# A kernel's memory map shifted by 480 bytes and padded, so that the tiles of the large matrix products begin at multiples of 64 bytes

## The chip, the cores and the metric

The kernel runs on one core of one Trainium2 chip. The metric is the device time of one execution in microseconds. An execution is timed from outside; a profiled execution gives besides a span, from its first to its last instruction.

## What is computed

One inference step of a decoder layer, in fp32, for a prompt of 1024 tokens (with 16 meta tokens ahead of it) and 8 running sequences with one new token each. Cut to what matters:

```python
q_g, k_g, v_g, r_g, lr_g, q_a, k_a, v_a, gate_a, gate_b = split(layer_norm(x) @ w_in)     # 1024 x 6672
y_g = gla_output(gated_linear_attention(q_g, k_g, v_g, log_a), r_g)                        # 4 heads, chunks
o_a = sliding_window_attention(q_a, k_a, v_a, rel_bias, sinks)                             # 16 heads, window 128
h1 = layer_norm(ALPHA * h + (sigmoid(gate_a) * y_g + sigmoid(gate_b) * o_a) @ w_out)       # 1024 x 1024
expert = two of 32, chosen by a router                                                     # tokens in blocks of 128
f = (silu(x @ w_gate[e]) * (x @ w_up[e])) @ w_down[e]                                      # 1024 x 512, twice; 512 x 1024
y = layer_norm(ALPHA * h1 + f)
```

## The kernel before

The tokens and the 8 samples fill nine blocks of 128 rows. Five engine programs, written by hand with semaphores, run through these stages; the order on every engine is the order of the text.

**Projections** (`project`, L2000 to L2002, about 15 to 320 us). For each of 20 groups of 128 output columns (`nd` units) and three triples of blocks, PE accumulates over 8 slices of the model dimension. The stationary operand is a weight tile `wn[...]` (128x128 of a 128x8x128 tile), the moving one a 128x384 slice of the transposed input `xa_hi` or `xa_lo`. One `lr` unit of each triple uses `wl` instead of `wn`.

**Attention** (`step` under `for g in range(G)`, about 333 to 970 us). 4 groups of heads times nine blocks. In each step two wide products of 512 columns (`wide`, called with banks 2 and 3) use the transposed block as the stationary operand and a weight slot `w_hi`, `w_lo` (three slots w0, w1, w2) as the moving one. The transposed block comes from `hT_hl`, two buffers loaded by POOL's queue; in the very first step of all, block 0 of group 0, it is `xa_hi` and `xa_lo`, still in memory. In the first step of each group the second product is made in two halves of 256 columns. Between the two products PE does scores, transposes and other small fp32 matmuls.

**Output product** (`o_product`, about 1029 to 1185 us): stationary `mT_hi`, `mT_lo`, moving `wo_hi`, `wo_lo`, 512 columns, followed by routing.

**Experts** (`up` and `down` in `m_step`, about 1240 to 1825 us): 32 blocks of 128 rows. Stationary `xT_hi`, `xT_lo`, `hT_hi`, `hT_lo`, moving `wm_hi`, `wm_lo`, 512 columns, 72 such matmuls a block. SP loads 6 MB of fp32 weights into `raw` for each block, ACT makes the high part (L1322) and DVE the low part (L1829). A final stage weighs and adds.

All large products are made by three matmuls each, from a high and a low part of both operands in the type fp32r, so that each streams its columns once:

```python
pe.matmul(out, x_hi, w_hi_, start=start, stop=False)          # L1960
pe.matmul(out, x_hi, w_lo_, start=False, stop=False)          # L1961
return pe.matmul(out, x_lo, w_hi_, start=False, stop=stop)    # L1962
```

The second argument of `pe.matmul` is the stationary operand, the third the moving one. In the projections the weights are stationary, L2000 to L2002, in the same pattern.

**The memory map.** Tensors are taken from a stack in the order of the text (`sb(stack, name, shape)`, L104 and after); the first one begins at byte 16,512 of a partition and each next one at the next multiple of 32 bytes. The `ExitStack`s s0, sW, sC, sD, sE and sF are closed again, so that the stages lie on top of each other: `w2_hi`, `wo_hi`, `xw` and `ya` all begin where `xa_hi` begins. Two pads exist already: `padW1` puts `w2_lo` where `xa_lo` begins, and `padW2` puts `braw` where `wn3` begins. A slice of the contraction moves the address by a multiple of 512 bytes in every one of these tiles (512 and 2048 in most, 1536 in xa). Start addresses worked out by adding up the sizes, modulo 512 bytes:

| tile | role | before | after |
|---|---|---|---|
| wn | stationary, projections | 256 | 0 |
| wl | stationary, projections (lr) | 160 | 128 |
| xa_hi, xa_lo | moving, projections; stationary, block 0 | 32 | 0 |
| hT_hl | stationary, attention | 256 | 0 |
| w0, w1, w2 (hi, lo) | moving, attention | 32 | 0 |
| mT_hi, mT_lo | stationary, output | 320 | 0 |
| wo_hi, wo_lo | moving, output | 32 | 0 |
| xT, hT (hi, lo) | stationary, experts | 96 | 64 |
| wm_hi, wm_lo | moving, experts | 96 | 64 |
| nraw, braw | loaded weights, projections and attention | 256 | 0 |
| raw | loaded weights, experts | 96 | 64 |
| kd, At | stationary, small fp32 products | 416 | 160 |
| vr, nd | moving or both, small fp32 products | 32 | 0 |

Of the kernel before, what the change touches and what calls it, by code (L numbers as in the profile page):

```python
# [36 lines left out]
P = 128  # L37
# [35 lines left out]
def build(nc, A, R):  # L73
# [24 lines left out]
    def sb(stack, name, shape, dt=F32):  # L98
        return stack.enter_context(nc.sbuf_tensor(name, shape, dt))

    both = ctx
# [21 lines left out]
    tok = sb(both, "tok", [P, NB])  # L123


    sB = ExitStack()
    xa_hi = sb(sB, "xa_hi", [P, 3, KC, T3], F32R)
    xa_lo = sb(sB, "xa_lo", [P, 3, KC, T3], F32R)
    s0 = ExitStack()
# [8 lines left out]
    relw = sb(s0, "relw", [32, HEADS, P])  # L138
    brow = sb(s0, "brow", [P, HEADS, LROW])
    prime = sb(s0, "prime", [16, 8])  # L140

    wn34 = [[sb(s0, f"wn{u}{i}", [P, KC, P], F32R) for i in range(2)] for u in (3, 4)]
    wn = [[sb(s0, f"wn{u}{i}", [P, KC, P], F32R) for i in range(2)] for u in range(3)] + wn34
# [8 lines left out]
    sW = ExitStack()  # L152
# [22 lines left out]
    w0_lo = sb(sW, "w0_lo", [P, KC, 512], F32R)  # L175
    w1_hi = sb(sW, "w1_hi", [P, KC, 512], F32R)
    w1_lo = sb(sW, "w1_lo", [P, KC, 512], F32R)
    padW2 = sb(sW, "padW2", [P, 184])
    braw = sb(sW, "braw", [P, 2, KC, 256])
    hT_hl = [sb(sW, f"hT_hl{s}", [P, 2, D], F32R) for s in range(2)]  # L180
    sink = sb(sW, "sink", [P, HEADS])
# [30 lines left out]
    sC = ExitStack()  # L212
# [28 lines left out]
    qks = sb(sS, "qks", [NS, G, NS])  # L241
    sS.close()
    hh = [sb(sC, f"hh{s}", [P, D]) for s in range(2)]
    mT_hi = [sb(sC, f"mT_hi{s}", [P, D], F32R) for s in range(2)]
    mT_lo = [sb(sC, f"mT_lo{s}", [P, D], F32R) for s in range(2)]
    h1T = sb(sC, "h1T", [P, D])
# [2123 lines left out]
```

## Time and profile before

| | |
|---|---|
| time, median of 3 runs | 1898.94 us (1898.0 to 1904.72) |
| span of the profiled execution | 1895.5 us, 28837 instructions; the page shows no other time of it |
| busy: PE, DVE, ACT, POOL | 1733.8 us (91%), 1219.9 (64%), 884.8 (47%), 309.4 (16%) |
| mean granted TensorE clock | 0.949 of 2.4 GHz |
| HBM read, written | 354.83 MB, 78.55 MB |

PE is the matmul side of TensorE, and its matmuls are pipelined: the page's duration of one reaches well into the next, so the busy time tells whether PE had work, and the distance between two starts tells what a matmul costs. The clock is given as a share of the full level of 2.4 GHz, the other level being half of it.

### The profile page before, as it was taken

How to read it: one execution, taken by the hardware profiler on the slowest of the kernel's cores; microseconds unless marked ns; L12 is line 12 of the kernel's file. 1: busy time of each engine (PE TensorE's matmuls, PEld its weight loads, DVE VectorE, ACT ScalarE, POOL GpSimd, SP SyncE). 2: the span in 40 equal slices, each digit the busy share in tenths (PEclk: the TensorE clock that was granted, in tenths of full speed). 3: DMA queues.
4: the chain of work that ended last, by engine and by line, in shares of the span. 5: the costliest groups of instructions: out<-in, count | busy, mean ns of one | idle time of the engine just before them, and what ended most of it. 6: DMA issues, size and time to landing. Idle time of an engine off the chain costs nothing.

```text
span 1895.5 us, 28837 instructions
## 1 busy us (share of the span) xinstructions
PE 1733.8 (91%) x9030; PEld 1463.8 (77%) x9030; DVE 1219.9 (64%) x1692; ACT 884.8 (47%) x1449; POOL 309.4 (16%) x391
## 2 busy tenths in 40 slices
PE   4899999899899999999999899379999999999955
PEld 4889999788788778878867687268888888888832
DVE  6411110478768767776773433968898898898817
ACT  4322221344444434444431122247777777777723
POOL 3200000122322132232220111010010010010025
PEclk9889999899999999999997899589999999999978
DMA  6379521433443442343359325389999999999854
GB/s 209 108 236 285 166 79 49 150 103 108 149 127 94 136 154 90 128 143 122 99 189 316 117 109 199 107 302 401 413 414 412 416 414 411 415 415 410 326 214 191
DMA packets 183314, 422.92 MB, mean 223 GB/s; under 512 B 24976, under 2 KB 123168, under 8 KB 158424
## 3 DMA queue, kind: packets, MB, share of 16 engines
q1 hardware_dynamic: 129776, 321.93, 46.0%
q0 software_dynamic: 20048, 69.06, 10.4%
q10 hardware_dynamic: 33408, 30.94, 4.7%
q8 instruction: 40, 0.66, 0.1%
q14 instruction: 42, 0.34, 0.1%
HBM read 354.83 MB, written 78.55 MB: 229 GB/s over the span
## 4 chain that ended last, share of the span: by engine, by line
PE 82%; issue 5%; DVE 5%; DMA 3%; POOL 2%; ACT 1%; POOLq 0%; SPq 0%; ACTq 0%; DVEq 0%
PE PS L1960 18%; PE PS L1961 18%; PE PS L1962 18%; PE PS L2000 4%; PE PS L2001 4%; PE PS L2002 4%; PE PS L2265 2%; PE PS L2058 2%; DMA hT_hl<-hl_dram 2%; PE PS L2103 1%; PE PS L2102 1%; PE PS L2133 1%; PE PS L2143 1%; PE PS L2084 1%; POOL hn L902 1%
## 5 line engine op out<-in xcount | busy, mean ns | idle before, releaser
L1829 DVE TENSOR_TENSOR wm_lo<-raw,wm_hi 128x2048 fp32r<-128x2048 f32 x192 | 434.2, 2289 | 71.0 <-ACT wm_hi L1322 66.2
L1322 ACT CAST wm_hi<-raw 128x2048 fp32r<-128x2048 f32 x192 | 363.4, 1912 | 74.8 <-PE PS L1962 45.4
L1960 PE MATMUL PS<-w_hi,hT_hl 128*128 128x512 f32 (+1 forms) x584 | 233.4, 400 | 14.8 <-DMA hT_hl<-hl_dram 9.1
L1961 PE MATMUL PS<-w_lo,hT_hl 128*128 128x512 f32 (+1 forms) x584 | 227.8, 390 | 0.0
L1962 PE MATMUL PS<-w_hi,hT_hl 128*128 128x512 f32 (+1 forms) x584 | 227.2, 389 | 0.0
L1960 PE MATMUL PS<-wm_hi,xT_hi 128*128 128x512 f32 x512 | 203.9, 398 | 2.9 <-DVE xT_lo L1891 2.9
L1962 PE MATMUL PS<-wm_hi,xT_lo 128*128 128x512 f32 x512 | 201.0, 393 | 0.0
L1961 PE MATMUL PS<-wm_lo,xT_hi 128*128 128x512 f32 x512 | 200.7, 392 | 0.0
L2000 PE MATMUL PS<-xa_hi,wn 128*128 128x384 f32 x480 | 163.1, 340 | 0.2 <-ACT ev L1080 0.2
L2002 PE MATMUL PS<-xa_hi,wn 128*128 128x384 f32 x480 | 162.4, 338 | 0.0
L2001 PE MATMUL PS<-xa_lo,wn 128*128 128x384 f32 x480 | 162.4, 338 | 0.0
L1960 PEld LDWEIGHTS PS<-w_hi,hT_hl 128*128 128x128 f32 x584 | 111.1, 190 | 38.5 <-issue 16.1
L1962 PEld LDWEIGHTS PS<-w_hi,hT_hl 128*128 128x128 f32 x584 | 111.2, 190 | 25.0
L1961 PEld LDWEIGHTS PS<-w_lo,hT_hl 128*128 128x128 f32 x584 | 111.3, 191 | 21.8
L1428 DVE TENSOR_TENSOR wn<-nraw,wn 128x1024 fp32r<-128x1024 f32 x20 | 25.1, 1253 | 159.3 <-ACT wn L1061 159.3
L1609 DVE RECIPROCAL Rt<-Et 128x512 f32<-128x512 f32 x36 | 120.7, 3352 | 3.2
L1217 ACT ACTIVATE Sc<-Sc,nmx 128x256 f32<-128x256 f32 (+1 forms) x144 | 69.9, 487 | 109.6 <-DVE nmx L1582 65.7
L1960 PEld LDWEIGHTS PS<-wm_hi,xT_hi 128*128 128x128 f32 x512 | 97.3, 190 | 22.8 <-DVE xT_lo L1891 2.8
L1962 PEld LDWEIGHTS PS<-wm_hi,xT_lo 128*128 128x128 f32 x512 | 97.0, 189 | 20.9
L1961 PEld LDWEIGHTS PS<-wm_lo,xT_hi 128*128 128x128 f32 x512 | 97.0, 189 | 19.5
L1960 PE MATMUL PS<-wm_hi,hT_hi 128*128 128x512 f32 x256 | 103.1, 403 | 4.5 <-DVE hT_lo L1909 4.5
L1002 POOL CAST xi<-idx_all 128x1 uint32 (+1 forms) x33 | 20.3, 615 | 507.9 <-PE PS L2265 462.6
(344 smaller groups left out, 3394.4 us busy)
## 6 DMA issues: line engine op xcount, KB each, us to landing
raw<-in_w_gate SPq DMA_DIRECT2D x64, 1024.0 KB, 6.8
raw<-in_w_up SPq DMA_DIRECT2D x64, 1024.0 KB, 7.3
raw<-in_w_down SPq DMA_DIRECT2D x64, 1024.0 KB, 8.4
hT_hl<-hl_dram POOLq DMA_DIRECT2D x70, 512.0 KB, 5.3
braw<-in_w_in SPq DMA_DIRECT2D x16, 1024.0 KB, 6.1
obuf_dram<-yb ACTq DMA_DIRECT2D x32, 512.0 KB, 8.3
nd_dram<-ev ACTq DMA_DIRECT2D x72, 192.0 KB, 2.1
nd<-nd_dram SPq DMA_DIRECT2D x36, 384.0 KB, 3.8
```

The costliest lines, as they stand in the source:

```text
L1217: act.activation(Sc[:, h, lo:], Sc[:, h, lo:], ACT.Exp, bias=nmx[:, h:h + 1], accum_out=su[:, h:h + 1])
L1322: act.copy(wm_hi[:, j], raw[:, j]).then_inc(m_hi[j // 4], 1)
L1609: dve.reciprocal(Rt[:], Et[:, 1:3]).then_inc(b_R, 1)
L1829: dve.tensor_tensor(wm_lo[:, j], raw[:, j], BF(wm_hi[:, j]), ALU.subtract).then_inc(m_lo[j // 4], 1)
L1960: pe.matmul(out, x_hi, w_hi_, start=start, stop=False)
L1961: pe.matmul(out, x_hi, w_lo_, start=False, stop=False)
L1962: return pe.matmul(out, x_lo, w_hi_, start=False, stop=stop)
L2000: pe.matmul(out, hi[:, k], xa_hi[:, tc, k], start=(k == 0), stop=False)
L2001: pe.matmul(out, hi[:, k], xa_lo[:, tc, k], start=False, stop=False)
L2002: last = pe.matmul(out, lo[:, k], xa_hi[:, tc, k], start=False, stop=(k == KC - 1))
L2058: last = pe.matmul(PS[:, half, k0:k0 + P], nd[s][r, 2 + c, :], ka[keys][r, :], start=True, stop=True)
L2265: last = pe.transpose(PS[:, bank + k // 4, (k % 4) * P:(k % 4 + 1) * P], parts[:, k], ident[:])
```

## The change

Three new tensors that nobody reads or writes are put into the memory map, and one is made larger: `pad0` of 480 bytes ahead of `xa_hi` moves everything after it, `padW3` of 288 bytes moves the tiles of the projections from `wn3` on, `padW2` grows by 288 bytes and moves `braw`, `hT_hl` and the small attention tiles by as much, and `padC` of 224 bytes moves `mT_hi`, `mT_lo` and `h1T`. No instruction changes.

```diff
     tok = sb(both, "tok", [P, NB])
 
 
+    pad0 = sb(both, "pad0", [P, 120])
+
     sB = ExitStack()
     xa_hi = sb(sB, "xa_hi", [P, 3, KC, T3], F32R)
@@
     prime = sb(s0, "prime", [16, 8])
+    padW3 = sb(s0, "padW3", [P, 72])
 
     wn34 = [[sb(s0, f"wn{u}{i}", [P, KC, P], F32R) for i in range(2)] for u in (3, 4)]
@@
     w1_lo = sb(sW, "w1_lo", [P, KC, 512], F32R)
-    padW2 = sb(sW, "padW2", [P, 184])
+    padW2 = sb(sW, "padW2", [P, 256])
     braw = sb(sW, "braw", [P, 2, KC, 256])
@@
     hh = [sb(sC, f"hh{s}", [P, D]) for s in range(2)]
+    padC = sb(sC, "padC", [P, 56])
     mT_hi = [sb(sC, f"mT_hi{s}", [P, D], F32R) for s in range(2)]
```

## Rows read from the trace of the kernel before

**Rows 1.** The page: rate of all DMA in 40 slices; the chain that ended last, by engine.

```profile
GB/s 209 108 236 285 166 79 49 150 103 108 149 127 94 136 154 90 128 143 122 99 189 316 117 109 199 107 302 401 413 414 412 416 414 411 415 415 410 326 214 191
...
PE 82%; issue 5%; DVE 5%; DMA 3%; POOL 2%; ACT 1%; POOLq 0%; SPq 0%; ACTq 0%; DVEq 0%
PE PS L1960 18%; PE PS L1961 18%; PE PS L1962 18%; PE PS L2000 4%; PE PS L2001 4%; PE PS L2002 4%; PE PS L2265 2%; PE PS L2058 2%; DMA hT_hl<-hl_dram 2%; PE PS L2103 1%; PE PS L2102 1%; PE PS L2133 1%; PE PS L2143 1%; PE PS L2084 1%; POOL hn L902 1%
```

**Rows 2.** Stretches: busy PE, PEld, DVE, ACT, POOL; clock, DMA share, GB/s.

```profile
110.00:300.00 190.00, 189.77 (x1043) 186.69 (x1043) 27.63 (x20) 46.50 (x67) 0.00 (x0) 0.98 0.63 190
365.00:970.00 605.00, 587.95 (x3405) 486.70 (x3404) 453.52 (x963) 264.96 (x841) 158.32 (x249) 0.99 0.38 122
1250.00:1790.00 540.00, 537.58 (x2537) 450.13 (x2536) 479.24 (x272) 425.05 (x303) 48.15 (x60) 1.00 1.00 405
```

**Rows 3.** Timeline of PE, an attention step (start us, duration); 21 rows between.

```profile
702.51 0.39 PE L1961 MATMUL PS<-w_lo,hT_hl 128*128 128x512 f32 x1
...
707.64 0.39 PE L1962 MATMUL PS<-w_hi,hT_hl 128*128 128x512 f32 x1
```

**Rows 4.** Timeline of PE, the output product; 20 rows between.

```profile
1080.07 0.40 PE L1962 MATMUL PS<-wo_hi,mT_lo 128*128 128x512 f32 x1
...
1084.97 0.40 PE L1962 MATMUL PS<-wo_hi,mT_lo 128*128 128x512 f32 x1
```

**Rows 5.** Timeline of PE, the projections; 15 rows between.

```profile
230.06 0.34 PE L2000 MATMUL PS<-xa_hi,wn 128*128 128x384 f32 x1
...
232.88 0.34 PE L2001 MATMUL PS<-xa_lo,wn 128*128 128x384 f32 x1
```

**Rows 6.** Timeline of PE, half products of a group's first attention step; 42 rows between.

```profile
505.49 0.28 PE L1960 MATMUL PS<-w_hi,hT_hl 128*128 128x256 f32 x1
...
510.50 0.28 PE L1961 MATMUL PS<-w_lo,hT_hl 128*128 128x256 f32 x1
```

**Rows 7.** Timeline of PE, the experts; 11 rows between.

```profile
1499.96 0.39 PE L1960 MATMUL PS<-wm_hi,xT_hi 128*128 128x512 f32 x1
...
1502.68 0.39 PE L1960 MATMUL PS<-wm_hi,xT_hi 128*128 128x512 f32 x1
```

**Rows 8.** Timeline of PE, attention block 0: 12 rows, then 29 rows between.

```profile
336.25 0.39 PE L1961 MATMUL PS<-w_lo,xa_hi 128*128 128x512 f32 x1
...
339.20 0.39 PE L1962 MATMUL PS<-w_hi,xa_lo 128*128 128x512 f32 x1
...
353.10 0.28 PE L1961 MATMUL PS<-w_lo,xa_hi 128*128 128x256 f32 x1
...
356.69 0.28 PE L1961 MATMUL PS<-w_lo,xa_hi 128*128 128x256 f32 x1
```

**Rows 9.** Groups of instructions, shapes kept apart: the first matmul of each kind.

```profile
L1960 PE MATMUL PS<-w_hi,hT_hl 128*128 128x512 f32 x536 | 219.7, 410 | 14.8 <-DMA hT_hl<-hl_dram 9.1 <-issue 5.6
L1960 PE MATMUL PS<-wm_hi,xT_hi 128*128 128x512 f32 x512 | 203.9, 398 | 2.9 <-DVE xT_lo L1891 2.9
L2000 PE MATMUL PS<-xa_hi,wn 128*128 128x384 f32 x480 | 163.1, 340 | 0.2 <-ACT ev L1080 0.2
L1960 PE MATMUL PS<-wm_hi,hT_hi 128*128 128x512 f32 x256 | 103.1, 403 | 4.5 <-DVE hT_lo L1909 4.5
L1960 PE MATMUL PS<-wo_hi,mT_hi 128*128 128x512 f32 x144 | 59.1, 410 | 0.0
L1960 PE MATMUL PS<-w_hi,hT_hl 128*128 128x256 f32 x48 | 13.7, 285 | 0.0
```

**Rows 10.** Timeline of PE, an lr unit of the projections; 5 rows between.

```profile
117.44 0.34 PE L2002 MATMUL PS<-xa_hi,wl 128*128 128x384 f32 x1
...
118.49 0.34 PE L2002 MATMUL PS<-xa_hi,wl 128*128 128x384 f32 x1
```

**Rows 11.** Groups of instructions: DVE's low parts, experts and projections.

```profile
L1829 DVE TENSOR_TENSOR wm_lo<-raw,wm_hi 128x2048 fp32r<-128x2048 f32 x192 | 434.2, 2289 | 71.0 <-ACT wm_hi L1322 66.2 <-POOL xi L1002 3.4
L1428 DVE TENSOR_TENSOR wn<-nraw,wn 128x1024 fp32r<-128x1024 f32 x20 | 25.1, 1253 | 159.3 <-ACT wn L1061 159.3
```

## The prediction, before the result was known

> **What bounds the kernel now.** I read the page first, then the stretches, then the matrix engine's timeline at single-instruction grain. The chain that ended last is 82% PE, and its longest links are the large products of L1960 to L1962 and L2000 to L2002 [rows 1]. The reader should see in the stretches that PE leaves almost nothing idle in the three long stages: 189.8 of 190 us in the projections, 588 of 605 us in the attention stage, 537.6 of 540 us in the experts, each at a granted clock of 0.98 to 1.00 [rows 2]. DVE is second in the experts with 479 of 540 us, and the DMA share there is 1.00 at 405 GB/s [rows 2], with slices of up to 416 GB/s [rows 1]. So a nanosecond saved per large matmul is a nanosecond of the kernel in the first two stages; in the experts two other resources stand close behind.
>
> Busy time doesn't price a matmul here, because the durations overlap: a 512-column one is shown as 398 to 410 ns, yet the next starts after 230. What counts is the distance from start to start. At the full level of 2.4 GHz one column per cycle would be 213.3 ns for 512 columns, 160.0 for 384, 106.7 for 256. The timeline shows this instead:
> - attention, 512 columns: 22 steps in 5.13 us, **233.2 ns** [rows 3]
> - output product, 512 columns: 21 steps in 4.90 us, **233.3 ns** [rows 4]
> - projections, 384 columns: 16 steps in 2.82 us, **176.2 ns** [rows 5]
> - attention, 256 columns: 43 steps in 5.01 us, **116.5 ns** [rows 6]
> - experts, 512 columns: 12 steps in 2.72 us, **226.7 ns** [rows 7]
> - attention, block 0, 512 columns: 13 steps in 2.95 us, **226.9 ns**, and 256 columns: 30 steps in 3.59 us, **119.7 ns** [rows 8]
>
> The same shape on the same code thus costs 233.2 ns in an ordinary block of the attention stage and 226.9 in its block 0. The moving tile is the same (w_hi and w_lo at 32 modulo 512); what differs is the stationary tile, hT_hl at 256 modulo 512 in one case and xa_hi at 32 in the other. In the experts both tiles lie at 96 modulo 512 and the figure is again 226.7, with DVE, ACT and the DMA queues all loaded, so the traffic of the others isn't what separates 227 from 233. Sorting by the address of the stationary tile minus that of the moving one: distance 0 modulo 512 gives 13.4 ns over the bare columns at 512 and 13.0 at 256, a constant; distance 224 or 288 gives 19.9 at 512, 16.2 at 384 and 9.8 at 256, growing with the columns.
>
> **The change, part by part.** No instruction is added, removed or reordered, no wait and no DMA issue; four pads move addresses. Queues, semaphores and the overlaying of one stage's tiles on another's stay as they were (braw still begins where wn3 does). The edits with one answer, the pads themselves, cost nothing: at most 768 bytes more of a partition are taken in any stage, and nobody reads them.
>
> What the moves do to the large products is that the distance becomes 0 modulo 512 in the projections (wn 256 to 0, xa 32 to 0), the attention stage (hT_hl 256 to 0, w 32 to 0) and the output product (mT 320 to 0, wo 32 to 0). In the experts both sides move together, 96 to 64, and the distance was 0 already. My working theory is that the distance decides, so the first three take the price of the distance-0 rows. The terms:
> - Projections: 480 matmuls on each of three lines [rows 9] is 1,440. The target at 384 columns isn't in the trace; as the excess at distance 0 was 13.0 and 13.4 at 256 and 512, I take 160.0 + 13.3 = 173.3 ns. 1,440 x (176.2 - 173.3) = 4.2 us gained. Bounds: nothing gained, or all of the 16.2 ns (23.3 us).
> - Attention, 512 columns: 3 x 536 = 1,608 [rows 9], x (233.2 - 226.8) = 10.3 us gained. Bounds: nothing, or 19.9 ns each (32.0 us).
> - Attention, 256 columns: 3 x 48 = 144 [rows 9], x (116.5 - 119.7) = 0.5 us **lost**. Bounds: 0.5 lost, or 1.4 gained.
> - Output product: 3 x 144 = 432 [rows 9], x (233.3 - 226.8) = 2.8 us gained. Bounds: nothing, or 20.0 ns each (8.6 us).
> - Experts: 3 x (512 + 256) = 2,304 [rows 9], distance unchanged: 0. Bounds: 6.4 ns lost each (14.7 us), or 13.4 gained (30.9 us).
> - The 72 matmuls with wl: distance 128 before and after, 0. Six matmuls at 117.44 to 118.49 us take 175 ns each [rows 10].
> - Small fp32 matmuls (kd, At, ka and va lie at 32 modulo 64 afterwards while vr and nd lie at 0): if the 3.2 ns of the 256-column case held for six in each of 36 steps, 0.7 us either way; I take 0.
> - DVE and ACT: DVE's low parts read and write both kinds of offset now. 128x2048 at offsets 96 takes 2289 ns, 128x1024 at offsets of 0 modulo 64 takes 1253 [rows 11]; twice the shorter is 2506, more than the longer, so an offset of 32 shows no price there. 0, on engines that wait for PE anyway; were PE's cover gone, DVE's 479 of 540 us in the experts would be next.
>
> Sum: 4.2 + 10.3 - 0.5 + 2.8 = 16.8 us. All of it lies on PE's path: where PE finishes a step earlier, what is late next in the attention stage is DVE (453 of 605 us busy), with far more room than the 0.3 us per step that is asked for. The profiled span is 1895.5 us; the page gives no other time of that execution, and the median of the three timed runs, 1898.9, is 3.4 above it. 1895.5 - 16.8 is a span of 1878.7, and against the median 1898.9 - 16.8 = **1882 us**. This case's own range, from half the attention gain without the projections to a slightly larger gain everywhere, is 1876 to 1892.
>
> Block 0 and an ordinary block differ by 6.3 ns although both load stationary tiles and stream moving ones alike [rows 3, 8]. The Trainium skill, SBUF — State Buffer, section "Who interferes with whom", gives TensorE two independent SBUF read ports, one for the moving operand and one for LDWEIGHTS, and says that PE never waits on anyone. By that rule alone the distance between the two tiles could not matter, and the sum would be 0, that is 1899 us.
>
> **The rivals.**
> - **Nothing changes** (the changed distance isn't the cause; a higher address bit or the order of the tiles is). For it: 224 and 288 are the only other distances at 512 columns, and wl at distance 128 costs 175 ns [rows 10], hardly below the 176.2 of wn [rows 5], so not every nearness helps. Against it: the 6.3 ns between block 0 and the rest. 1899 us. The rule of two independent ports in the Trainium skill, SBUF — State Buffer, would make it so.
> - **Alignment itself pays.** Every moving tile of the trace lies at 32 modulo 64, so none of these rows shows an aligned one; if the excess comes from reads that begin off a 64-byte boundary, it goes altogether. Projections 23.3, attention 32.0 and 1.4, output 8.6: 65.3 us, 1834. The experts could add up to 30.9, but at a DMA share of 1.00 and 405 GB/s against the best slice of 416 they may add little; a quarter of it gives 1826 us. Against it: aligning the stationary tile alone didn't help, 256 modulo 512 is the slower one. The Trainium skill, TensorE: Matmul & The Clock Gate, section "Back-to-back issue gap", has columns / 2.4 GHz plus about 2.5 ns; as an estimate by that page the first three stages would gain some 56 us, which makes 1842 us, and no row here at 512 columns comes that close.
> - **Slower: a stationary tile at 0 modulo 64 is what costs.** All the rows at 233 ns have the stationary tile at 0 modulo 64, all those at 227 have it at 32. If that decides, projections, attention and output stay as they are, and the experts, whose xT and hT move from 96 to 64, rise from 226.7 to 233.1: 2,304 x 6.4 = 14.7 us, 1914 us. It decides once one expert step costs over 227 ns, since the experts are PE-bound. Against it: wl lies at 32 modulo 64 and still costs 175, not 173.3 [rows 10].
>
> **How the numbers follow.** Distance 0.50 (1882), nothing 0.17 (1899), alignment itself 0.19 (1826), slower 0.14 (1914). A measurement of this kernel can tell about 0.5% from no change, 9.5 us. Faster by more: 0.47 of the first case and all of the third, 0.66. Within: 0.03 and 0.17, 0.20. Slower: 0.14. The range leaves out the slower case and the far tail of the aligned one: 1824 to 1904.
>
> **What would show it.** In the profile after: start-to-start distance of 226.7 ns in an ordinary attention block and in the output product, 173.3 in the projections, 120 for the 256-column ones, 226.7 unchanged in the experts. The prediction is wrong if the attention stage keeps 233 (nothing changes), if any 512-column step falls below 225 (alignment itself), or if the experts rise to 233 (slower). PE idle appearing in the attention stage before DVE results would mean that the step isn't PE-bound once it is shorter.

## The result and the profile after

The change gains 0.44%: the median of 20 runs is 1891.18 us against 1899.8 for 20 runs of the kernel before on the same chip, a ratio of 0.9956 with a 95% interval of 0.9941 to 0.9970, that is 8.4 us (5.7 to 11.2). The forecast was 1882 us and 16.8 us, so the sign came out, and so did the shorter step behind it, but the size was off by half. The profiled span is 1894.3 us, only 1.2 below the 1895.5 of before; one pair of profiles doesn't show the gain, and a later section says why.

Code lines are four higher than before (L1960 is now L1964, L2000 now L2004). First the start-to-start distances, as in [rows 3 to 8]. Timeline of PE in an ordinary attention step, from the first matmul of a 512-column product (3 rows shown, then one after 7 left out, and one after 12):

```profile
697.86 0.48 PE L1964 MATMUL PS<-w_hi,hT_hl 128*128 128x512 f32 x1
698.17 0.40 PE L1965 MATMUL PS<-w_lo,hT_hl 128*128 128x512 f32 x1
698.41 0.40 PE L1966 MATMUL PS<-w_hi,hT_hl 128*128 128x512 f32 x1
...
700.26 0.39 PE L1965 MATMUL PS<-w_lo,hT_hl 128*128 128x512 f32 x1
...
703.21 0.39 PE L1966 MATMUL PS<-w_hi,hT_hl 128*128 128x512 f32 x1
```

From 700.26 to 703.21 there are 13 steps in 2.95 us, 226.9 ns: the forecast rate, where [rows 3] had 233.2. But the ten steps before take 2.40 us. Over all undisturbed products of the stage (a product here is the run of 24 matmuls that fills one result) the median steps by position are 314, 234, 233, 236, 224, 231, 235, 228, 232, 230 ns, and 227 only from the eleventh on. At distance 224 the steps were 315, 231, 231, 236, 234, 231, 235, 233, 234, 231 and went on so, 233.2 on average. Over positions two to ten the change thus saves 13 ns in all (2083 against 2096), and only the 13 steps behind them save 6.7 each (226.7 against 233.4). The mean without the first step is 228.4, not 226.8.

The output product (24 rows between), the projections (16 between), the half products (37 between) and the experts (12 between):

```profile
1079.41 0.39 PE L1964 MATMUL PS<-wo_hi,mT_hi 128*128 128x512 f32 x1
...
1085.07 0.39 PE L1965 MATMUL PS<-wo_lo,mT_hi 128*128 128x512 f32 x1
...
229.87 0.33 PE L2004 MATMUL PS<-xa_hi,wn 128*128 128x384 f32 x1
...
232.81 0.33 PE L2006 MATMUL PS<-xa_hi,wn 128*128 128x384 f32 x1
...
503.51 0.28 PE L1964 MATMUL PS<-w_hi,hT_hl 128*128 128x256 f32 x1
...
508.07 0.28 PE L1966 MATMUL PS<-w_hi,hT_hl 128*128 128x256 f32 x1
...
1499.79 0.39 PE L1965 MATMUL PS<-wm_lo,xT_hi 128*128 128x512 f32 x1
...
1502.74 0.39 PE L1966 MATMUL PS<-wm_hi,xT_lo 128*128 128x512 f32 x1
```

That is 25 steps of 226.4 ns (233.3 in [rows 4]), 17 of 173 (176.2 in [rows 5]), 38 of 120.0 (116.5 in [rows 6]) and 13 of 226.9 (226.7 in [rows 7]). Every settled rate is the forecast one. Groups of PE's instructions by form, answering [rows 9]:

```profile
L1964 PE MATMUL PS<-w_hi,hT_hl 128*128 128x512 f32 x536 | 217.8, 406 | 17.5 <-DMA hT_hl<-hl_dram 11.0 <-issue 6.4
L2004 PE MATMUL PS<-xa_hi,wn 128*128 128x384 f32 x480 | 161.3, 336 | 0.0
L1964 PE MATMUL PS<-w_hi,hT_hl 128*128 128x256 f32 x48 | 13.8, 288 | 0.0
```

The counts are unchanged. What the reader is to see is the last column of the first row: PE sat idle 17.5 us ahead of L1964 instead of 14.8 ahead of L1960, and 11.0 instead of 9.1 of it wait for the hT_hl load. A faster PE arrives earlier at a load that doesn't come earlier. The stretches, answering [rows 2]:

```profile
110.00:300.00 190.00, 190.00 (x1067) 186.67 (x1066) 28.25 (x20) 46.98 (x68) 0.00 (x0) 0.98 0.64 192
365.00:970.00 605.00, 584.60 (x3424) 488.33 (x3423) 457.39 (x967) 264.74 (x845) 155.69 (x244) 0.99 0.40 126
970.00:1250.00 280.00, 219.95 (x1083) 176.38 (x1081) 134.49 (x262) 57.53 (x73) 32.43 (x25) 0.77 0.51 180
1250.00:1790.00 540.00, 537.53 (x2540) 451.28 (x2539) 479.89 (x273) 425.19 (x303) 48.05 (x60) 1.00 0.99 405
```

In the same 190 us of the projections PE now starts 1067 matmuls, not 1043. In the third stretch, which the change was not to touch, the granted clock is 0.77, and it was 0.80 in the same stretch of before. Counted from the first matmul, PE is 4.6 us ahead of before at the end of the projections and 7.7 at the end of the attention stage, and then loses 6.2 of it in 40 us of state update, where stretches at a granted clock of one half, 1.2 GHz, take 27.3 us instead of 13.6. Unequal stretches of this kind stand in every pair of profiles, on either side.

### The profile page after: what moved, and what is told of

Same layout as the page of the kernel before. It is cut to its first block, busy times and chain, and to the rows that moved or that the text cites. A ratio compares the mean times of both kernels' runs of the same rounds, so it can differ in the third digit from the quotient of the medians.

```text
span 1894.3 us, 28837 instructions
## 1 busy us (share of the span) xinstructions
PE 1728.7 (91%) x9030; PEld 1464.7 (77%) x9030; DVE 1220.3 (64%) x1692; ACT 883.2 (47%) x1449; POOL 309.2 (16%) x391
## 3 DMA queue, kind: packets, MB, share of 16 engines
q0 software_dynamic: 20048, 69.06, 10.3%
## 4 chain that ended last, share of the span: by engine, by line
PE 82%; issue 5%; DVE 5%; DMA 4%; POOL 2%; ACT 1%; POOLq 0%; SPq 0%; DVEq 0%; ACTq 0%
PE PS L1964 18%; PE PS L1966 18%; PE PS L1965 18%; PE PS L2004 4%; PE PS L2006 4%; PE PS L2005 4%; PE PS L2269 2%; PE PS L2062 2%; DMA hT_hl<-hl_dram 2%; PE PS L2107 1%; PE PS L2106 1%; PE PS L2147 1%; PE PS L2137 1%; PE PS L2088 1%; POOL hn L906 1%
## 5 line engine op out<-in xcount | busy, mean ns | idle before, releaser
L1964 PE MATMUL PS<-w_hi,hT_hl 128*128 128x512 f32 (+1 forms) x584 | 231.6, 397 | 17.5 <-DMA hT_hl<-hl_dram 11.0
L1964 PE MATMUL PS<-wm_hi,xT_hi 128*128 128x512 f32 x512 | 203.7, 398 | 3.0 <-DVE xT_lo L1895 3.0
L2004 PE MATMUL PS<-xa_hi,wn 128*128 128x384 f32 x480 | 161.3, 336 | 0.0
L1964 PEld LDWEIGHTS PS<-w_hi,hT_hl 128*128 128x128 f32 x584 | 111.5, 191 | 38.8 <-issue 19.1
L1964 PEld LDWEIGHTS PS<-wm_hi,xT_hi 128*128 128x128 f32 x512 | 97.3, 190 | 22.9 <-DVE xT_lo L1895 2.8
L1964 PE MATMUL PS<-wm_hi,hT_hi 128*128 128x512 f32 x256 | 103.4, 404 | 4.5 <-DVE hT_lo L1913 4.5
```

Source lines behind the costliest of these rows:

```text
L2004: pe.matmul(out, hi[:, k], xa_hi[:, tc, k], start=(k == 0), stop=False)
```

## The experiments

Sixteen kernels. All ratios are against runs of the kernel before on the same chip, made together with them (its medians there were 1894.9 to 1897.6 us). Three quantities, in us, are worked out from the starts in each trace: the start of the attention stage counted from the first matmul ("projections end"); the sum of steps of the 512-column matmuls from the second product of the first attention step to the second product of the last (35 of the 36 steps); and what the small matmuls and the waits take there besides ("other", without the 26 to 27 us of the 256-column ones). None of the three is free of stretches at half clock.

| kernel | distance: projections, attention | median us | ratio, 95% interval | projections end | 512-column sum | other |
|---|---|---|---|---|---|---|
| before | 224, 224 | | | 318.2 | 386.2 | 201.1 |
| before again (f4) | 224, 224 | 1895.9 | 0.9986 (0.9970 to 1.0001) | 318.7 | 388.9 | 204.1 |
| the change | 0, 0 | 1891.2 | 0.9956 (0.9941 to 0.9970) | 313.6 | 379.3 | 204.9 |
| e1, distance alone | 0, 0 | 1896.1 | 1.0017 (0.9997 to 1.0037) | 320.4 | 379.4 | 205.1 |
| e7, e1 with nraw back | 0, 0 | 1895.2 | 0.9977 (0.9956 to 0.9997) | 315.7 | 381.2 | 205.9 |
| e8, the change with nraw at 32 | 0, 0 | 1889.4 | 0.9955 (0.9933 to 0.9978) | 315.1 | 378.4 | 204.8 |
| e2, the 480 bytes alone | 224, 224 | 1899.2 | 1.0024 (1.0009 to 1.0039) | 315.4 | 384.2 | 201.7 |
| e11, projections alone | 0, 224 | 1900.4 | 1.0017 (0.9998 to 1.0036) | 320.2 | 386.1 | 201.7 |
| f3, e11 with nraw back | 0, 224 | 1892.7 | 0.9976 (0.9962 to 0.9991) | 314.8 | 384.2 | 200.4 |
| e12, attention alone | 224, 0 | 1898.0 | 1.0006 (0.9989 to 1.0024) | 318.3 | 381.4 | 207.1 |
| f1, attention alone, all aligned | 224, 0 | 1892.6 | 0.9976 (0.9961 to 0.9991) | 315.2 | 381.0 | 202.9 |
| e5, before, few loads | 224, 224 | 1885.6 | 0.9932 (0.9907 to 0.9957) | 315.3 | 380.5 | 184.5 |
| e6, the change, few loads | 0, 0 | 1871.1 | 0.9870 (0.9835 to 0.9905) | 314.4 | 374.4 | 184.7 |
| f2, e12, few loads | 224, 0 | 1875.5 | 0.9876 (0.9855 to 0.9897) | 315.9 | 374.4 | 184.7 |
| e9, before, early loads | 224, 224 | 1886.6 | 0.9948 (0.9931 to 0.9965) | 318.6 | 388.7 | 186.3 |
| e10, the change, early loads | 0, 0 | 1879.7 | 0.9912 (0.9894 to 0.9930) | 313.6 | 384.6 | 190.4 |

**Is it the distance?** The 480 bytes taken out and the other pads kept (e1), or the 480 bytes alone (e2):

```diff
-    pad0 = sb(both, "pad0", [P, 120])        # e1, against the changed kernel
```

```diff
+    pad0 = sb(both, "pad0", [P, 120])        # e2, against the kernel before
```

> The stationary tiles wn, hT_hl and mT are moved to 32 modulo 512, where the moving tiles xa, w and wo lie already, and nothing else is shifted: the distance is 0 modulo 512, no large tile of these stages is at a multiple of 64. Distance theory: settled start-to-start times of 227 ns (512 columns), 173 (384) and 120 (256), and 0.994 to 0.998 of the time of the kernel before, as the change itself. Alignment theory (both tiles must be at 0 modulo 64): 233, 176 and 116.5 ns and no difference in time.

> Only the shift of the whole memory by 480 bytes, without the three other pads: the moving tiles lie at 0 modulo 512, the stationary ones of the first three stages at 224 or 288, so the distances are those of before. Distance theory: 233, 176 and 116.5 ns as before and a ratio of 0.998 to 1.002. Alignment of the moving tile as the cause: 227 and 173 ns and a ratio of 0.994 to 0.998.

The steps follow the distance and not the alignment. With stationary and moving tiles both at 32 modulo 64 (e1) they settle at 227, 173.3 and 120 ns; with the moving tiles at 0 modulo 512 and distance 224 (e2) the attention and output steps stay at 233.2. The 384-column steps of e2 settle at 173.3 too, which was to be the mark of the alignment account; a later section shows that the kernel before can run at that rate as well. The times don't follow the steps: e1 gains nothing, and e2, at 1.0024, lies above the range expected for it.

**Which distances are cheap?** Two kernels with other pads gave each stage a distance of its own, each run once, for its profile.

> One look at five other distances of stationary minus moving tile, modulo 512: projections 32, attention 64, output product 128, experts' up 256, experts' down 32. If the distance counts modulo 64, attention, output and up show 227 ns and projections and down the dearer rate (176 ns at 384 columns, 233 at 512). If it counts modulo 512 all five show the dearer rate. If the excess is graded with the distance, values between.

> One look at five more distances modulo 512: projections 256, attention 384, output product 32, up 64, down 448. Modulo 64: projections 173 ns, attention, up and down 227, output 233. Modulo 512: all at the dearer rate.

| distance modulo 512 | 0 | 32 | 64 | 128 | 224, 288 | 256 | 384 | 448 |
|---|---|---|---|---|---|---|---|---|
| 512 columns, mean ns | 227.2 to 228.4 | 232.8, 233.2 | 233.3 | 232.5 | 233.2 | 227.7 | 232.6 | 229.3 |

Timeline of PE in an attention step at distance 384 (e4; 13 rows between), 14 steps of 232.1 ns:

```profile
699.68 0.39 PE L1965 MATMUL PS<-w_hi,hT_hl 128*128 128x512 f32 x1
...
702.93 0.40 PE L1967 MATMUL PS<-w_hi,hT_hl 128*128 128x512 f32 x1
```

Neither expected pattern came: not every multiple of 64 is cheap, and not 0 alone. 0 and 256 are cheap, 32, 64, 128, 224, 288 and 384 are not, and 448 lies between. On these eight values the mark is a distance of 0 modulo 256, not the multiples of 64 to which the change moved its tiles. At 384 columns 0, 32 and 256 all gave 173.3. The experts, whose distance the change left at 0, show that the steps are paid in time: from the first expert matmul to the last they take 596.7 us before, 600.6 in e3 (down at 32) and 607.8 in e4 (up at 64, down at 448). The steps alone would add 3.9 us in e3 (768 matmuls of 232.8 instead of 227.8 ns) and 9.8 in e4. Both kernels ran once only, in 1903.8 and 1913.6 us.

**Why does e1 gain nothing? First, the projections.** In e1 PE stands still once, near 170 us (about 153 us after the first matmul, as the expectations count). PE's weight load behind that gap in the timeline of e1, and SP's queue at that time (first store of xa to hl_dram, first load of nraw behind the 18 stores) before, after, and in e1, and what ACT's next cast of nraw waited for in the three:

```profile
172.20 0.19 PEld L2002 LDWEIGHTS PS<-xa_hi,wn 128*128 128x128 f32 x1 [3.74 <-ACT ev L1084]
```

```profile
121.98 1.92 SPq L635 DMA_DIRECT2D hl_dram<-xa_hi  x1
...
160.03 5.33 SPq L576 DMA_DIRECT2D nraw<-in_w_in  x3
...
166.93 1.05 ACT L1061 CAST wn<-nraw 128x1024 fp32r<-128x1024 f32 x1 [10.40 <-DMA nraw<-in_w_in]
```

```profile
122.81 1.91 SPq L639 DMA_DIRECT2D hl_dram<-xa_hi  x1
...
158.08 4.97 SPq L580 DMA_DIRECT2D nraw<-in_w_in  x3
...
164.56 1.05 ACT L1065 CAST wn<-nraw 128x1024 fp32r<-128x1024 f32 x1 [8.90 <-DMA nraw<-in_w_in]
```

```profile
123.00 1.65 SPq L637 DMA_DIRECT2D hl_dram<-xa_hi  x1
...
163.73 4.99 SPq L578 DMA_DIRECT2D nraw<-in_w_in  x3
...
170.72 1.04 ACT L1063 CAST wn<-nraw 128x1024 fp32r<-128x1024 f32 x1 [13.91 <-DMA nraw<-in_w_in]
```

The next weights queue behind 18 stores of xa on SP. From the first store to the load behind them SP takes 38.0 us before, 35.3 after, where xa lies at 0 modulo 512 instead of 32, and 40.7 in e1; PE asks for the weights at 168.5 us (172.20 - 3.74) and waits. The wait costs more than itself. Busy PE, PEld, DVE, ACT, POOL; clock, DMA share, GB/s of e1 right behind it:

```profile
173.20:176.60 3.40, 3.40 (x12) 3.40 (x11) 0.85 (x1) 1.52 (x2) 0.00 (x0) 0.50 1.10 348
```

For 3.4 us the granted clock is 0.50, 1.2 GHz, and a step takes 320 ns, which costs some 1.6 us more (an estimate from 320 against 173.3 ns). e3, e4 and e11, the other kernels with a wait of 4.0 to 4.8 us there, have such a stretch behind it too, and none of the rest has one at that place. I took nraw for the cause: its 256 KB loads take 5.4 us in e1 and 4.7 before and after, and in e1 it lies at 32 modulo 64. Two kernels tested that. e7 puts nraw back at 256 modulo 512, and e8 moves it to 32 in the changed kernel:

```diff
+    padN = sb(s0, "padN", [P, 56])           # e7, against e1; e8: [P, 8], and 8 again ahead of ev
     nraw = [sb(s0, f"nraw{i}", [P, KC, P]) for i in range(3)]
```

> The distance-only kernel, all tiles of the large products at 32 modulo 64 bytes as before, but nraw back at 256 modulo 512. Theory (the distance gives the gain, and nraw at 32 modulo 64 bytes took it away again in the kernel that had the distances alone): nraw's 256 KB loads take 4.7 us again instead of 5.4, the gap of 3.8 us at about 153 us is gone, the spacings stay at 227, 173.3 and 120 ns, and the ratio is 0.994 to 0.998, like that of the change. Rival (the moving tiles have to lie at 0 modulo 64 for a gain in time): the ratio stays at 1.000 to 1.003 with or without the gap.

> The changed kernel with nraw alone moved to 32 modulo 64 bytes. Theory (nraw's address slows its loads and opens the gap): nraw's 256 KB loads take 5.3 to 5.5 us, a gap of some 4 us stands at about 153 us, and the ratio to the kernel before is 0.998 to 1.001. Rival (nraw's address doesn't matter): loads 4.7 us, no gap, ratio 0.994 to 0.997.

The theory was half right. e7 has loads of 4.7 us, stores of 38.0 us, a longest step there of 1.3 us (3.8 in e1) and a ratio of 0.9977. In e8 the loads did slow down to 5.2 us, but there was no gap, the stores took 35.4 us and the ratio stayed at 0.9955. Over all profiles the 18 stores took 37.7 to 38.1 us with xa at 32 modulo 512 and nraw at 256 (eight), 34.9 to 35.6 with xa at 0 wherever nraw lies (six), and 40.6 to 40.7 with xa at 32 and nraw at 32, 64 or 288 (four). The stores go with the address of xa, and with nraw's where xa lies at 32; xa lay at no other address, so whether 0 modulo 64 would do isn't shown. The two shorter times leave a gap of 1.3 us at most; behind 40.6 us the shorter projections are lost again in one wait and the half clock that follows it. f3 and e11 show it with the projections alone:

```diff
+    padW3 = sb(s0, "padW3", [P, 72])         # e11 and f3; padW2 256, and 56 ahead of hT_hl
+    padN = sb(s0, "padN", [P, 56])           # f3 alone
```

> The kernel before with the distance of the projections alone at 0 modulo 512 (wn at 32, xa at 32); the attention stage stays at 224, the output product at 288. Theory (the 176.7 ns of the projections before are one of two states at distance 224, and other executions run at 173.3 there already): the projections show 173.3 ns, but the time gains 0 to 3 us only, ratio 0.998 to 1.001. Rival (the term of 4.2 us holds in every execution): ratio 0.996 to 0.998.

> The kernel before with the distance of the projections alone at 0 and nraw back at 256 modulo 512. Theory (the gap of 4 us at 152 us after the stores to hl_dram took the gain of the projections away): the stores take 38.0 us instead of 40.6, the gap is 0.5 to 1.3 us, the projections end 2 to 3 us earlier than in the profile before, ratio 0.998 to 1.000. Rival (the distance gives no time in the projections at all): ratio 1.001 to 1.003 as without moving nraw back.

e11 has the gap (a step of 4.1 us, stores 40.6) and 1.0017; in f3 the longest step there is 0.6 us and the ratio 0.9976, a little better than its theory. e11's ratio is above both of its ranges, neither of which had counted the gap.

**The projections' rate before is one of two.** e5, whose code and addresses in the projections are those of before, shows this (17 rows between):

```profile
229.74 0.34 PE L2002 MATMUL PS<-xa_lo,wn 128*128 128x384 f32 x1
...
232.86 0.34 PE L2002 MATMUL PS<-xa_lo,wn 128*128 128x384 f32 x1
```

18 steps of 173.3 ns at distance 224, and the projections end 2.9 us earlier than in the execution of [rows 5]. Of the eight profiles at distance 224 four run mostly at 176.7 (before, e9, e12, f4) and four mostly at 173.3 (e2, e5, f1, f2); all ten at another distance (0, 32 or 256) run at 173.3. Each of the eight changes its rate on the way at least once, and from 95 us on every change stands right behind a longer step or stretch: at about 100 us, behind the half clock that ends near 117, at 143 or at 169 us. In between the rate holds. So the 4.2 us of [rows 5] were the upper end of what this term is worth.

**Second, the attention stage: does the wait for hT_hl swallow the gain?** e5, e6 and f2 load hT_hl for the first two blocks only, so that no load can be late; most blocks use a stale tile:

```diff
-                if not (isinstance(n, int) and n == G * NB - 1):
-                    hT_load((b + 1) % NB if isinstance(b, int) else b + 1, 1 - s, n + 1)
+        hT_load(1, 1, 1)                      # ahead of the loops
+        hT_load(2, 0, 1)
```

> The kernel before with hT_hl loaded only for the first two blocks that need it; the other 68 of 70 loads are left out, so most attention blocks use a stale stationary tile. Theory (part of the gain is given back in waits for the hT_hl loads ahead of the wide product): no wait on hT_hl is left, PE's other time in the attention steps falls from 201 to about 190 us, and the time is 9 to 15 us below the kernel before, ratio 0.992 to 0.995. Rival (the loads cost PE nothing): ratio 0.998 to 1.001.

> The changed kernel with hT_hl loaded only for the first two blocks that need it, the other 68 of 70 loads left out. Theory (part of the gain is given back in waits for the hT_hl loads): the waits are gone here too, so the difference to the kernel before without loads is the full 11 to 12 us (projections 4, attention 6.4, output 1), ratio 0.985 to 0.990 to the kernel before. Rival (nothing is given back there): the difference to the kernel before without loads stays at about 8 us, as with loads.

> The kernel before with the distance of the attention stage alone at 0 (tiles at 32) and hT_hl loaded for the first two blocks only, the other 68 of 70 loads left out, so most blocks use a stale stationary tile. Theory (the waits for hT_hl swallow the gain of the attention stage): without them the gain appears, 5 to 7 us below the kernel before without loads (0.9932), ratio 0.989 to 0.991. Rival (the distance gives no time there in any case): ratio 0.992 to 0.995.

Here the waits are out of the account. Without the loads the stage's other time is 184.5, 184.7 and 184.7 us, so the small matmuls, whose tiles moved as well, cost the same; the 512-column sum falls from 380.5 to 374.4 in both kernels with distance 0, and the ratios are 0.9932, 0.9870 and 0.9876: the attention distance alone is worth 0.56%, 10.6 us, with no wait behind it. The two intervals leave some 6 us of doubt on either side, and the trace accounts for 5.2 to 5.4 (6.1 to 6.2 of the 512-column steps, less 0.8 to 0.9 for those of 256). e5 and e6 came out in the ranges of their theories, f2 below its own (0.989 to 0.991), and nothing in its profile says why. With the loads, the seven profiles at distances that are not 0 (before, f4, e2, e3, e4, e11, f3) have 200.4 to 204.1 us of other time, mean 201.7, and the six at distance 0 (the change, e1, e7, e8, e12, f1) 202.9 to 207.1, mean 205.1. Some 3.4 us go back, and idle time of PE is most of it: ahead of the wide products it rises from 15.2 to 17.7 us on average, in the whole stretch from 17.5 to 20.7. The two ranges overlap, so a single pair of profiles wouldn't show it. Waits of PE in the attention stage (line, what for, us in total, times, longest), the two longest each for e12 and f2, which differ by the loads alone:

```profile
PE PS L1961 <- DMA hT_hl<-hl_dram: 10.3, 6, 2.8
PE PS L1961 <- issue: 9.4, 9, 2.4
```

```profile
PE PS L2071 <- issue: 4.6, 1, 4.6
PE PS L2086 <- issue: 2.0, 6, 0.6
```

These waits, too, cost more than themselves. Behind the first step of the stage, the thirteen profiles with the loads in place have 10.2 to 20.5 us at half clock, and all but two of these stretches begin within 3 us of a wait of 1.5 us or more (before: waits end at 516.6, 639.3, 676.4 and 832.8 us, half clock begins at 516.8, 639.6, 677.2 and 834.2); a wait at 479.0 has none. e5, e6 and f2 have neither such waits nor half clock there. That accounts for the 512-column sum of e5, 5.7 us below that of before at the same distance.

The attention distance with the loads in place, once with the tiles at 32 (e12), once with everything moved by 480 bytes (f1):

```diff
+    padH = sb(sW, "padH", [P, 72])           # e12; f1: pad0 of 120 and padH of 8
     hT_hl = [sb(sW, f"hT_hl{s}", [P, 2, D], F32R) for s in range(2)]
```

> The kernel before with the distance of the attention stage alone at 0 modulo 512 (hT_hl at 32, w at 32). Theory (most of the measured gain is the attention stage's): 227 ns there with the start of each product dearer, attention steps 0.2 us shorter, ratio 0.995 to 0.998. The projections, whose code and addresses are those of before, may show 176.7 or 173.3 ns. Rival (the gain needs the alignment or the projections): ratio 0.999 to 1.002.

> Everything moved by 480 bytes, and hT_hl by 32 more, so that the attention stage has distance 0 with both tiles at 0 modulo 512, while the projections keep distance 224 and the output product 288. Theory (aligned tiles leave the DMA side fast enough for the attention gain to be realised): stores to hl_dram 35.4 us in all, hT_hl loads 5.3 to 5.5 us, ratio 0.995 to 0.998. Rival (the attention gain is lost in the hT_hl waits whatever the alignment): ratio 0.999 to 1.003, as with the distance of the attention stage alone at 32.

e12 missed: its 512-column sum is 4.8 us shorter than in the profile before, and its other time 6.0 longer, ratio 1.0006. f1 gained as expected, 0.9976. In its profile the projections ran at 173.3 ns and in e12's at 176.7, which is 3.1 us, and its other time is 4.2 us shorter; its hT_hl loads were no faster (5.8 us, 5.7 in e12), so the alignment of that tile isn't shown to be the reason.

**A version with the loads issued earlier.** The load for the block after next goes onto POOL's queue right behind the `rr` operation of the step that has just used the buffer, ahead of that step's tail, instead of at the start of the next step:

```diff
                 pool.tensor_tensor(rr[:], rr[:], gn[:], ALU.mult).then_inc(b_rg, 1)
+                if not (isinstance(n, int) and n >= G * NB - 2):
+                    hT_load((b + 2) % NB if isinstance(b, int) else b + 2, s, n + 2)
```

> The kernel before, with each hT_hl load issued earlier on POOL: right behind the rr operation of the step that has just used the buffer, instead of at the start of the next step. Theory (PE waits there because the load is issued late on POOL): most of the wait on hT_hl in the first product goes, PE's other time in the attention steps falls from 201 to about 190 us, and the ratio is 0.992 to 0.996. Rival (the load is late because of the DMA engines, not of its issue): ratio 0.998 to 1.001, the wait on hT_hl stays near 9 us.

> The changed kernel with the same earlier issue of the hT_hl loads. Theory (the change gives back 2 to 4 us in waits for hT_hl): the ratio to the kernel before is 0.985 to 0.990, and the difference to the kernel before with early loads is 9 to 12 us, over the change's own 8. Rival: the difference stays at 8 us or less.

Waits of PE in the attention stage, e9 and then e10:

```profile
PE PS L2086 <- issue: 9.3, 4, 3.2
```

```profile
PE PS L2090 <- issue: 12.2, 6, 4.0
```

No wait for hT_hl is left in either. Both are faster than what they were made from, and e10, at 1879.7 us and 0.9912, beats both kernels of this case. Its ratio misses the expected 0.985 to 0.990: a new wait stands at the transposes of Sc, in the steps behind a group's first (probably because no earlier wait lets the other engines catch up; no run tests that), and it is again longer for the faster PE (12.2 against 9.3). Behind the stage's first step e10 is at half clock for 13.7 us and e9 for 3.4. The difference between e10 and e9 is 0.36%, 6.9 us, the change's own 8 or less as its rival had it; the intervals leave some 5 us on either side, so the 9 to 12 of the theory aren't excluded.

**The kernel before once more.**

> The kernel before, unchanged, as a run of its own. Ratio 0.998 to 1.002. Its projections run either at 176.7 ns as in the first profile or at 173.3 as in the kernel before without loads; either tells how often the rate comes, and the span differs by no more than 4 us from 1895.5.

The ratio is 0.9986, and the span of its profile 1905.2 us, 9.7 above that of before and outside what was expected. The projections end 0.5 us later, the attention stage 5.6, the state update 2.6 more, at other stretches of half clock. A pair of profiles of this kernel can't show 8 us, and an identical program, timed as a kernel of its own, can come out 0.14% off.

## Why the prediction was right or wrong

**What bounds the kernel, and the distance.** Right in the main. PE's step is what counts, and it follows the distance between the two operands' addresses: a single pad of 288 bytes ahead of hT_hl (e12) takes the attention stage's settled step from 233 to 227 ns with the same code. The Trainium skill, SBUF — State Buffer, section "Who interferes with whom", calls the two read ports of PE independent. By that the distance would cost nothing; the measured 6 ns decide against it for this pair of tiles, though no run shows where in the chip they arise. That the distance has to be 0 modulo 512 was too narrow: 256 does as well. And "a nanosecond saved per large matmul is a nanosecond of the kernel" didn't hold in the first two stages, as the waits below show.

**Projections, 4.2 us.** The profile paid 4.6. The 176.2 read off 16 steps was really 176.7. But the price before is 176.7 or 173.3 by the execution, and I had one. Over the six profiles with the code and addresses of before in this stage (before, f4, e9, e12, e5, f2) it ends at 317.5 on average, over the three with those of the change (the change, e6, e10) at 313.9: 3.6 us.

**Attention, 512 columns, 10.3 us.** This is the step that failed, a term mis-sized. I multiplied 1,608 matmuls by a settled difference of 6.4 ns. But a product of 24 begins with ten steps that are hardly cheaper than before. Counted in e5 and f2, which differ in this distance alone, the 67 first steps cost the same (21.3 and 21.2 us), the 1,474 inner ones fall from 343.8 to 336.6 us, 4.8 ns each, and the 67 last ones rise from 21.2 to 22.1: the term is 6.3 us. The row that would have told it was in the trace: block 0 and the experts start in the same way, and I read only their settled part. The mean over the profiles with loads falls from 385.9 to 380.1, 5.8 us.

**What is late next.** I named DVE and its room of 453 of 605 us. It was the hT_hl load, a transfer that waits for POOL's queue, and it was already in [rows 9] with 9.1 us. It took back 3.4 us of the 11.3 that the other terms leave. The second failed step, then, is that a wait already visible on the bounding engine was priced as if it stayed the same length.

**Attention, 256 columns, 0.5 us lost.** Right: 120.0 ns, and the sum rises by about 0.6.

**Output product, 2.8 us.** A product of 48 falls from 11.28 to 11.00 us, so nine give 2.5. In the profile the stage gained 0.6, because a stretch at half clock fell on the last product (12.51 us, 11.28 before).

**Experts, 0.** Right, with the stationary tile at 64. The slower rival fell with it.

The terms as measured: 3.6 + 5.8 - 0.6 - 3.4 + 2.5 = 7.9 us, against 8.4 timed. The sum is good to some 3 us at best, as the differences between identical programs show.

**An unpriced part.** The pads themselves were costed at nothing. For the instructions that is true, but they move DMA targets and sources: with xa at 0 modulo 512 its 18 stores finish 2.7 us sooner, and the shorter projections stay fed. They do so with stores of 38.0 us as well (e7, f3), but not with those of 40.6 in e1, e3, e4 and e11, where a pad had moved nraw. That the change didn't fall into this was luck as far as the prediction goes.

**The rivals.** "Nothing changes" fell with the steps. "Alignment itself pays" fell for PE: no settled step is below 226 ns with any alignment. The Trainium skill, TensorE: Matmul & The Clock Gate, section "Back-to-back issue gap", has N / 2.4 + 2.5 ns for the isolated gap of a single matmul, 216 ns at 512 columns; the steps here, each with a weight load of its own, don't come down to it. In the DMA stores the new address of xa did pay, and that isn't what the rival said. That the change gains by less than it should because of a load was not among the rivals.

**What stays open.** Why e2, with projections at 173.3 and unchanged waits, timed 1.0024; why e12's other time is 4.2 us above f1's; and what chooses between 176.7 and 173.3 behind each interruption. With f4 at 0.9986, differences of 0.2% between kernels can't be told apart here.

## What to carry to other kernels

Price a matmul as it comes in its product: the first ten steps of a run and the settled ones separately, times how many of each. When an engine that bounds a stage gets faster, its existing waits for transfers grow; look them up, with the stretch at half clock behind each long one, and subtract them before the sum is called final. And a pad is no null edit: list every DMA source and target that it moves, and take a second profile of the unchanged kernel before a 3 ns difference from one execution is multiplied by 1,440.

## What was not expected of the hardware

- The step of a 512-column fp32r matmul depends on the distance of its two SBUF operands: 227 ns at 0 or 256 modulo 512, 232.5 to 233.3 at 32, 64, 128, 224, 288 and 384, 229.3 at 448. At 256 columns it is another order: 120.0 at 0, 118.7 at 384, 116.5 to 116.8 at 224, 113.6 or 117.8 at 64.
- At distance 0 the cheap rate comes only after ten steps of a product (one of 314 ns, then nine of 224 to 236); at 224 it never comes.
- At 384 columns and distance 224 the same program settles at 176.7 in one execution and at 173.3 in another, and can switch within one (e2, at 144 us), always behind an interruption of the even steps.
- Eighteen stores of 512 KB from SBUF took 35.3 us with the source at 0 modulo 512 and 38.0 at 32; loads of 256 KB took 4.6 to 4.8 us with the target at 0 or 256 modulo 512 and 5.2 to 5.5 at 32, 64, 224 and 288, so that a multiple of 64 isn't enough there.
- A wait of 3.8 us of PE (e1) was followed, 1 us after its end, by 3.4 us at a granted clock of 0.50, in which a 384-column step took 320 ns instead of 173.3.
